# The last four half blocks of the down projection multiplied whole in float32

## The chip, the cores and the metric

The kernel runs as one program on the 8 cores of one Trainium2 chip. Cores 0 to 3 are one die, cores 4 to 7 the other. Every core computes 64 of the 512 tokens with all the weights; nothing is exchanged between cores. The metric is the device time in microseconds of the slowest core, lower is better. TensorE is called PE below (PEld is its weight load), VectorE is DVE, ScalarE is ACT, GpSimdE is POOL, SyncE is SP.

## The reference, cut to what matters

One decoder layer on x (512 tokens, 2048 wide), all in float32. The change touches the down projection, the last matmul of the second sub-layer; the second layer norm behind it ends the kernel.

```python
def conv_ffn(u, w_up, conv_w, conv_b, w_down):
    h = u @ w_up                              # 2048 -> 2 * 5632
    ...                                       # causal conv of width 3 over tokens
    a, g = jnp.split(y, 2, axis=-1)
    return (jax.nn.silu(g) * a) @ w_down      # 5632 -> 2048

x = layer_norm(ALPHA * x + (1.0 + g2) * conv_ffn(u, ...), ln2_g, ln2_b)
```

## The kernel before, in words

**Weights as a stream.** All weights come from HBM as blocks of 128 x 2048 float32 (1 MB), issued in order by SP into a ring of buffers (`ring`, and in the second sub-layer three more, `more`). A block has two halves of 128 x 1024. `HALVES` numbers them all in the order in which they are used; `raw_half(h)` is the float32 half in its ring buffer. The very last block is issued as two transfers of 512 KB, so that its first half can land before its second; the second counts on the semaphore `last_in`.

**High and low parts.** PE multiplies float32 inputs marked `fp32r` in a faster and less exact way. To keep the exactness, each half is split: ACT copies it into an fp32r buffer (`wH`, line 593, the high part), and DVE subtracts that from the raw half (`wL`, line 850, the low part). The step is called "prep". `low_ready(h)` is the semaphore on which PE waits for half h, and on which SP waits before it refills a ring buffer. The activations are split in the same way. In the trace, buffers 4 to 7 of `wH` and `wL` are called `wHmore` and `wLmore`.

**The down projection.** `w_down` is taken in 11 groups ("dn" 0 to 10) of 512 rows; each has 8 halves, and half `part` covers output columns `c = part // 2` (512 wide, PSUM bank 4 + c) and two of four row tiles. `prod` (128 x 4 x 64) is the product of the gate with the other branch, `vHL` its high and low parts side by side. A half costs four fp32r products with a moving side of 512 columns: twice `vHL` (128 columns, high and low at once) with the high weights, and twice the high part (64 columns) with the low weights. Rows 64 to 127 of the bank collect the share of the low activations.

**The order.** One list, `PLAN`, written by `make_plan`, gives the order of the steps, and each engine walks it and does its own part. Preps are put 4 halves ahead of the multiplication in the last group (`W_RING`), 6 in the rest of the second sub-layer. At the end of the list stand, with "dn 10":

- `mm` of the group's parts 0 to 7, numbered `tail` to `tail + 7`;
- `skip` 0 and 1 (behind part 0): two float32 products that put the residual into the banks of the result;
- `out` c (line 1070, DVE): multiplies the columns c with the gate row, behind parts 1, 3, 5 and 7;
- `fold` 0 to 3: float32 products (one for each `out`) that add the halves of `out` across partitions; fold 0 stands behind part 5, folds 1 to 3 behind part 7;
- `stats` and `final`: the layer norm (lines 1074 to 1113 on DVE) and the two output transfers (line 553).

A "warm" step on ACT (line 780) loads the table for the square root ahead of the last group's preps.

Of the kernel before, what the change touches and what calls it, by code (L numbers as in the profile page):

```python
# [31 lines left out]
T = 512  # L32
KT = D // P
TT = T // P
OWN = T // CORES
# [33 lines left out]
def weight_units():  # L69

    units = [("first", k, 1) for k in range(KT)]
    units += [("ka", j, 2) for j in range(FIRST_HEADS, AH)]
    units += [("q", g, 8) for g in range(5)]
    units += [("vg", h, 4) for h in range(GH)]
    units += [("va", h, 2) for h in range(AH)]
    units += [("wo", g, 8) for g in range(4)]
    for j in range(PAIRS):
        units += [("ua", j, 8), ("ug", j, 8)] + [("dn", j - 1, 8)] * (0 < j < PAIRS - 2)
    return units + [("dn", j, 8) for j in range(PAIRS - 3, PAIRS)]


LN_PIECES = 12
HALVES = [(what, i, part) for what, i, n in weight_units() for part in range(n)]
FIRST_HALF = {(what, i): h for h, (what, i, part) in reversed(list(enumerate(HALVES)))}
LAST_HALF = {(what, i): h for h, (what, i, part) in enumerate(HALVES)}

# [14 lines left out]
def make_plan():  # L101
# [177 lines left out]
    plan, split = [], 0  # L279
    for step, i in base:  # L280
        ahead = AHEAD if FIRST_HALF["ua", 0] <= i < tail else W_RING
        while step == "mm" and split < min((i + ahead) // 2 * 2, len(HALVES)):
            plan.append(("prep", split))
            split += 1
        plan.append((step, i))
# [6 lines left out]
def stream_blocks():  # L292

    blocks, seen = [], set()
    for step, i in PLAN:
        item = ("w", i // 2) if step == "prep" else (step, i)
        if step in ("prep", "ada", "x") and item not in seen:
            seen.add(item)
            blocks.append(item)
    return blocks  # L300
# [42 lines left out]
def build(nc, x_t, x_nat, c_in, pos_rows, w_first, w_stream, w_ada_t, w_gate, vec, tok_rows, span_win,  # L343
# [145 lines left out]
    def low_ready(h):  # L489
        return S["w_lo"], h + 1  # L490

    def block_ready(item):
        n = BLOCK_AT[item]
        return landed[SLOTS[n]], 16 * SLOT_COUNT[n]

    def raw_half(h):

        slot = ring[SLOTS[BLOCK_AT["w", h // 2]]]
        size = FIRST_W if HALVES[h][0] == "first" else HALF
        return slot[:, h % 2 * size:(h % 2 + 1) * size], size  # L500

    def split_half(h):
        return wH[W_SLOTS[h]], wL[W_SLOTS[h]]
# [19 lines left out]
    with nc.Block() as block:  # L523
# [46 lines left out]
        def _(act):  # L570
# [16 lines left out]
            for step, i in PLAN:  # L587
                if step == "prep":
                    raw, size = raw_half(i)
                    act.wait_ge(*((S["last_in"], 16) if i == len(HALVES) - 1 else block_ready(("w", i // 2))))  # L590
                    if W_BEFORE[i] is not None:
                        act.wait_ge(S["w_used"], W_BEFORE[i] + 1)
                    A_(split_half(i)[0][:, 0:size], raw, ACT.Copy).then_inc(S["w_hi"], 1)  # L593
# [559 lines left out]
        def _(pe):  # L1153
# [9 lines left out]
            def weights(h):  # L1163

                what, i, part = HALVES[h]
                hi, lo = split_half(h)
                last = None
                pe.wait_ge(*low_ready(h))
                if what == "first":

                    pe.wait_ge(S["ul_ready"], i + 1)
                    ends = (i == 0, i == KT - 1)
                    if i == 0:
                        pe.wait_ge(S["silu_c"], 1)
                    for b in range(GH + FIRST_HEADS):
                        cols = slice(b * P, (b + 1) * P)
                        three(bank(b), hi[:, cols], lo[:, cols], uH[:, i, :], uL[:, i, :], *ends)

                    cols = slice((GH + FIRST_HEADS) * P, FIRST_W)
                    last = three(bank(7, RANK), hi[:, cols], lo[:, cols], uH[:, i, :], uL[:, i, :], *ends)  # L1180
                elif what == "ka":
                    if part == 0:
                        pe.wait_ge(S["ka_ready"], i - FIRST_HEADS + 1)
                    for kk in range(8):
                        k = 8 * part + kk
                        cols = slice(kk * P, (kk + 1) * P)
                        last = three(bank(KA_BANK[i]), hi[:, cols], lo[:, cols], uH[:, k, :], uL[:, k, :],
                                     k == 0, k == KT - 1)
                elif what in ("q", "wo", "ua", "ug"):

                    aH, aL = {"q": (uwH, uwL), "wo": (oH, oL)}.get(what, (u2H, u2L))
                    b = Q_BANK[i] if what == "q" else Y_BANK[i] if what == "wo" else H_BANK[what == "ug"]
                    if part == 0:
                        if what == "q":
                            pe.wait_ge(S["uw_ready"], 2)
                            if i == 1:
                                pe.wait_ge(S["ka_ready"], 6)
                            elif i >= 2:
                                pe.wait_ge(S["q_ready"], i - 1)
                        elif what == "wo":  # L1200
                            pe.wait_ge(S["o_ready"], 1 if i < 2 else 2)
                        elif i:
                            pe.wait_ge(S["h_ready"], 2 * i - 1 + (what == "ug"))

                            if i >= 2:
                                pe.wait_ge(S["ln_ready"], min(2 * i - 3 + (what == "ug"), LN_PIECES))
                            if 2 * i - 3 + (what == "ug") > LN_PIECES:
                                pe.wait_ge(S["grow_ready"], min(2 * i + 1 + (what == "ug") - LN_PIECES, 8))
                        else:
                            pe.wait_ge(S["y_step"], 8)  # L1210
                    for kk in range(2):
                        k = 2 * part + kk
                        if what == "wo" and k % 4 == 0:
                            pe.wait_ge(S["ol_ready"], k // 4 + 1)
                        if what == "ua" and i == 0 and k % 4 == 0:
                            pe.wait_ge(S["u2l_ready"], k // 4 + 1)
                        cols = slice(kk * T, (kk + 1) * T)
                        last = three(bank(b, Q), aH[:, k, 0:Q], aL[:, k, 0:Q], hi[:, cols], lo[:, cols],
                                     k == 0, k == KT - 1)
                elif what == "vg":  # L1220

                    zH, zL = ZB[0]
                    rows = slice(i * Q, (i + 1) * Q)
                    if part == 0 and i == 0:
                        pe.wait_ge(S["biased"], AH)
                    pe.wait_ge(S["zl_ready"], 4 * part + 4)
                    at = ps[0:Q, VG_BANK + i // 2, i % 2 * DV:(i % 2 + 1) * DV]
                    for kk in range(4):
                        k = 4 * part + kk
                        cols = slice(kk * DV, (kk + 1) * DV)  # L1230
                        last = three(at, zH[:, k, rows], zL[:, k, rows], hi[:, cols], lo[:, cols], k == 0, k == KT - 1)
                elif what == "va":
                    g, r = 1 + i // 4, i % 4
                    zH, zL = ZB[g % 2]
                    rows = slice(r * Q, (r + 1) * Q)
                    if part == 0 and r == 0:
                        pe.wait_ge(S["pt_ready"], AH)
                    pe.wait_ge(S["zl_ready"], g * KT + 8 * part + 8)
                    at = ps[0:Q, VA_BANK + i // 4, r * P:(r + 1) * P]
                    for kk in range(8):  # L1240
                        k = 8 * part + kk
                        cols = slice(kk * P, (kk + 1) * P)
                        last = three(at, zH[:, k, rows], zL[:, k, rows], hi[:, cols], lo[:, cols], k == 0, k == KT - 1)
                else:

                    v = vHL[i % 2]
                    c, k0 = part // 2, part % 2 * 2
                    if part == 0:
                        pe.wait_ge(S["vl_ready"], i + 1)
                        if i == 0:  # L1250
                            pe.wait_ge(S["y_step"], 8)
                    for kk in range(2):
                        k = k0 + kk
                        cols = slice(kk * T, (kk + 1) * T)
                        mm(bank(DN_BANK + c), v[:, k, :], hi[:, cols], i == 0 and k == 0, False)
                        last = mm(bank(DN_BANK + c, OWN), v[:, k, 0:OWN], lo[:, cols], False,
                                  i == PAIRS - 1 and k == 3)
                last.then_inc(S["w_used"], 1)
# [338 lines left out]
```

## Time and profile before

| what | value |
|---|---|
| runs shown | 977.56, 981.63 and 977.18 us, median 977.56 |
| profiled execution, slowest core (3), first to last instruction | 964.0 us; its own device time is not shown beside it, the median of the runs is 13.6 us above this span |
| other cores' spans | 958.9 to 963.7 us |
| PE, DVE, ACT, POOL busy, of the span | 87%, 88%, 60%, 1% |
| mean rate of the transfers | 330 GB/s |

The trace has, for each core, when each instruction ran and what it waited for. PE's instructions overlap: a matmul's record lasts longer than the distance to the next one's start, so costs of PE are read from the distances between starts. A float32 product stands in the trace as two matmul records, an fp32r product as one.

### The profile page before, as it was taken

The numbers are of one execution on the slowest core, as the hardware profiler recorded it, in microseconds if no ns is written. First come the engines' busy times: TensorE is split into PE (matmuls) and PEld (weight loads), VectorE is DVE, ScalarE is ACT, GpSimd is POOL, SyncE is SP. The second block draws the span as 40 slices with busy tenths as digits, with TensorE's granted clock in tenths as the row PEclk, the third lists the DMA queues.
The fourth block names the chain that finished last, engine by engine and source line by source line (L and its number), as shares of the span: only waits on it lengthen the run. The fifth ranks groups of instructions, "written<-read, shape, count | busy, mean of one in ns | idle before, by whom it ended". The sixth has DMA issues, their size and how long they took to land.

```text
span 964.0 us, 10749 instructions; the slowest of 8 cores (958.9 to 964.0 us)
## 1 busy us (share of the span) xinstructions
PE 837.7 (87%) x3834; PEld 550.7 (57%) x3834; DVE 846.9 (88%) x1086; ACT 578.0 (60%) x828; POOL 11.3 (1%) x7
## 2 busy tenths in 40 slices
PE   2767868997898889979999799998987999989986
PEld 1545546784465467968875456554544555545553
DVE  7887888789999999988889889987989988878987
ACT  1311213545444554747676599786776877978873
POOL 0000000000000000000000000000004000000000
PEclk9998999998999999999999889999998999999998
DMA  8999999998999999999999999999999999999993
GB/s 274 329 332 328 343 339 342 341 336 293 335 343 346 318 343 332 330 343 342 329 335 343 344 325 338 344 336 324 346 349 331 339 348 346 330 348 345 341 335 127
DMA packets 46777, 317.88 MB, mean 330 GB/s; under 512 B 5283, under 2 KB 5605, under 8 KB 9856
## 3 DMA queue, kind: packets, MB, share of 16 engines
q1 hardware_dynamic: 45074, 311.32, 95.0%
q10 hardware_dynamic: 1651, 5.89, 2.1%
q8 instruction: 30, 0.49, 0.2%
q14 instruction: 22, 0.18, 0.1%
HBM read 316.40 MB, written 0.52 MB: 329 GB/s over the span
## 4 chain that ended last, share of the span: by engine, by line
DMA 45%; DVE 35%; PE 11%; ACT 5%; issue 4%; DVEq 0%; SPq 0%; ACTq 0%
DMA ring<-w_stream 19%; DMA more<-w_stream 15%; DVE wL L850 14%; PE ps L1155 11%; DMA ring<-w_ada_t 9%; DVE ring L858 8%; DVE wLmore L850 4%; ACT wH L593 3%; DMA ring<-w_first 1%; DVE zL L1034 1%; ACT u2f L795 1%; DVE kA L953 1%; DVE wsum L1000 0%; DMA vecs<-vec 0%; DVE tmp L949 0%
## 5 line engine op out<-in xcount | busy, mean ns | idle before, releaser
L850 DVE TENSOR_TENSOR wL<-ring,wH 128x1024 fp32r<-128x1024 f32 (+1 forms) x230 | 268.3, 1210 | 53.7 <-ACT wH L593 53.2
L593 ACT ACTIVATE wH<-ring 128x1024 fp32r<-128x1024 f32 (+1 forms) x230 | 230.7, 1044 | 110.2 <-DMA ring<-w_stream 98.0
L858 DVE CUSTOM_DVE_ANT_0 ring<-ring,csil 128x2048 f32<-128x2048 f32 x96 | 218.4, 2285 | 15.0 <-DMA ring<-w_ada_t 14.7
L1155 PE MATMUL ps<-uH,wH 128*128 128x512 f32 x208 | 89.1, 429 | 49.4 <-DVE uL L905 29.3
L850 DVE TENSOR_TENSOR wLmore<-ring,wHmore 128x1024 fp32r<-128x1024 f32 x68 | 85.2, 1299 | 7.9 <-ACT wHmore L593 7.7
L1155 PE MATMUL ps<-uL,wH 128*128 128x512 f32 x208 | 87.3, 420 | 0.0
L1155 PE MATMUL ps<-uH,wL 128*128 128x512 f32 x208 | 87.3, 420 | 0.0
L850 DVE TENSOR_TENSOR wLmore<-more,wHmore 128x1024 fp32r<-128x1024 f32 x64 | 75.1, 1217 | 6.7 <-ACT wHmore L593 6.7
L1155 PEld LDWEIGHTS ps<-uH,wH 128*128 128x128 f32 x208 | 41.0, 197 | 68.5 <-issue 35.0
L596 ACT ACTIVATE uH<-tmp,mod 128x512 fp32r<-128x512 f32 x16 | 11.6, 723 | 112.9 <-DVE tmp L900 112.9
L593 ACT ACTIVATE wHmore<-ring 128x1024 fp32r<-128x1024 f32 x68 | 68.5, 1058 | 15.3 <-DMA ring<-w_stream 14.2
L1155 PE MATMUL ps<-wHmore,u2H 128*66 128x512 f32 x176 | 72.1, 410 | 5.3 <-DVE wLmore L850 5.3
L1155 PE MATMUL ps<-wHmore,u2L 128*66 128x512 f32 x176 | 71.6, 407 | 0.0
L593 ACT ACTIVATE wHmore<-more 128x1024 fp32r<-128x1024 f32 x64 | 64.0, 1051 | 12.2 <-DMA more<-w_stream 12.0
L1155 PE MATMUL ps<-wH,u2H 128*66 128x512 f32 x176 | 70.0, 398 | 1.3 <-DVE wL L850 1.3
L1155 PE MATMUL ps<-wLmore,u2H 128*66 128x512 f32 x176 | 71.1, 404 | 0.0
L1155 PE MATMUL ps<-wH,u2L 128*66 128x512 f32 x176 | 70.4, 400 | 0.0
L1155 PE MATMUL ps<-wL,u2H 128*66 128x512 f32 x176 | 70.1, 398 | 0.0
L1155 PE MATMUL ps<-PT,xn 128*128 128x264 f32 x256 | 62.6, 393 | 0.3 <-ACT zt L707 0.3
L1155 PEld LDWEIGHTS ps<-PT,xn 128*128 128x128 f32 x256 | 48.1, 194 | 9.4 <-issue 1.6
L1155 PE MATMUL ps<-wH,zH 128*66 128x128 f32 (+1 forms) x192 | 47.1, 270 | 5.8 <-DVE wL L850 4.8
L1155 PEld LDWEIGHTS ps<-uH,wL 128*128 128x128 f32 x208 | 41.2, 198 | 11.3
(218 smaller groups left out, 1481.2 us busy)
## 6 DMA issues: line engine op xcount, KB each, us to landing
ring<-w_stream SPq DMA_DIRECT2D x140, 1024.0 KB, 15.8
ring<-w_ada_t SPq DMA_DIRECT2D x96, 1024.0 KB, 12.4
more<-w_stream SPq DMA_DIRECT2D x48, 1024.0 KB, 20.7
ring<-w_first SPq DMA_DIRECT2D x8, 912.0 KB, 13.6
xk<-x_t SPq DMA_DIRECT2D x16, 256.0 KB, 14.1
xn<-x_nat ACTq DMA_DIRECT2D x4, 1024.0 KB, 11.5
ring<-w_stream SPq DMA_DIRECT2D x2, 512.0 KB, 19.7
out<-outf SPq DMA_DIRECT2D x2, 256.0 KB, 2.1
```

Source lines behind the costliest of these rows:

```text
L593: A_(split_half(i)[0][:, 0:size], raw, ACT.Copy).then_inc(S["w_hi"], 1)
L596: A_(uH[:, i, :], tmp4[:, i % 2, :], ACT.Identity, bias=mod[:, SHIFT1 + i:SHIFT1 + i + 1])\
L795: A_(u2f[:, k, :], ps[:, UT_BANK[c % 2], f * Q:(f + 1) * Q], ACT.Identity, scale=lnA[:, 0, k:k + 1], bias=lnA[:, 1, k:k + 1]).then_inc(S[" ...
L850: V.tensor_tensor(lo[:, 0:size], raw, hi[:, 0:size].bitcast(F32), ALU.subtract)\
L858: V.tensor_tensor_reduce(out=slot[:], in0=slot[:], in1=csil[:], scale=1.0, scalar=0.0, op0=ALU.mult, op1=ALU.add, accum_out=mod[:, i:i + 1])\
L953: V.tensor_tensor(kA[:, i, :], t1, t2, ALU.add).then_inc(S["rot_step"], 1)
L1034: V.tensor_tensor(zL[:, k, :], zt[:, (i - 1) % 3, :], zH[:, k, :].bitcast(F32), ALU.subtract)\
L1155: return nc.tensor.matmul(out_, lhsT, rhs, start=first, stop=last, skip_group_check=True)
```

## The change

Two constants name the last four halves: `END_WHOLE = 4`, `SPLIT_END = len(HALVES) - 4`. They are parts 4 to 7 of dn 10, that is, output columns 1024 to 2047 for the last 512 rows. No prep is planned for them, so ACT's four copies and DVE's four subtractions are gone. PE waits for their transfers itself and multiplies the raw float32 half with the float32 `prod`: two float32 products for each half in place of four fp32r ones. The order in which the blocks are transferred stays the same.

```diff
@@ constants
+END_WHOLE = 4
+SPLIT_END = len(HALVES) - END_WHOLE
@@ make_plan
-        while step == "mm" and split < min((i + ahead) // 2 * 2, len(HALVES)):
+        while step == "mm" and split < min((i + ahead) // 2 * 2, SPLIT_END):
@@ stream_blocks
-        item = ("w", i // 2) if step == "prep" else (step, i)
-        if step in ("prep", "ada", "x") and item not in seen:
+        item = ("w", i // 2) if step == "prep" or step == "mm" and i >= SPLIT_END else (step, i)
+        if item[0] in ("w", "ada", "x") and item not in seen:
@@ ACT, step prep
-                    act.wait_ge(*((S["last_in"], 16) if i == len(HALVES) - 1 else block_ready(("w", i // 2))))
+                    act.wait_ge(*block_ready(("w", i // 2)))
@@ PE, weights(h)
-                hi, lo = split_half(h)
                 last = None
-                pe.wait_ge(*low_ready(h))
+                if h < SPLIT_END:
+                    hi, lo = split_half(h)
+                    pe.wait_ge(*low_ready(h))
...
                     v = vHL[i % 2]
                     c, k0 = part // 2, part % 2 * 2
+                    if h >= SPLIT_END:
+                        pe.wait_ge(*((S["last_in"], 16) if h == len(HALVES) - 1 else block_ready(("w", h // 2))))
+                        raw = raw_half(h)[0]
+                        for kk in range(2):
+                            last = mm(bank(DN_BANK + c, OWN), prod[:, k0 + kk, :], raw[:, kk * T:(kk + 1) * T], False,
+                                      k0 + kk == 3)
+                        last.then_inc(S["w_used"], 1)
+                        return
```

## Rows read from the trace of the kernel before

**Rows 1.** The cores: span and mean granted TensorE clock.

```profile
core 3: 964.0 us, clock 0.957
...
core 5: 963.0 us, clock 0.959
...
core 7: 963.7 us, clock 0.944
```

**Rows 2.** The page's chain that ended last, core 3: shares by engine.

```profile
DMA 45%; DVE 35%; PE 11%; ACT 5%; issue 4%; DVEq 0%; SPq 0%; ACTq 0%
```

**Rows 3.** Ends of the chains: cores 3, then 5 (start, us, engine, line).

```profile
943.25 13.36 PE ps L1155 x44
...
945.48 1.07 ACT wHmore L593
946.58 1.24 DVE wLmore L850
947.86 7.79 PE ps L1155 x24
```

**Rows 4.** Timeline, core 3: start, duration, engine, operation, idle before it.

```profile
944.27 1.88 PE L1155 MATMUL ps<-x,fold 128*128 128x512 f32 x4
...
946.43 3.92 ACT L593 ACTIVATE wHmore<-ring 128x1024 fp32r<-128x1024 f32 x4 [1.03 <-DMA ring<-w_stream]
...
947.53 2.36 DVE L850 TENSOR_TENSOR wLmore<-ring,wHmore 128x1024 fp32r<-128x1024 f32 x2 [0.67 <-ACT wHmore L593]
...
948.55 0.39 PE L1155 MATMUL ps<-wL,vHL 128*64 128x512 f32 x1
...
949.81 0.68 DVE L1070 TENSOR_TENSOR yHL<-ps,g2row 128x512 f32<-128x512 f32 x1
...
950.41 2.35 DVE L850 TENSOR_TENSOR wLmore<-ring,wHmore 128x1024 fp32r<-128x1024 f32 x2
...
953.61 0.40 PE L1155 MATMUL ps<-wLmore,vHL 128*64 128x512 f32 x1
...
953.85 2.74 PE L1155 MATMUL ps<-yHL,fold 128*128 128x512 f32 x6
954.12 0.69 DVE L1070 TENSOR_TENSOR yHL<-ps,g2row 128x512 f32<-128x512 f32 x1 [0.16 <-PE ps L1155]
```

**Rows 5.** Core 3's last two weight transfers, by line: starts, time to landing.

```profile
L547 SPq DMA_DIRECT2D ring<-w_stream x1: 328/328/328, 928.4 to 928.4; - x1
...
DMA to landing us min/median/max: 19.3/19.3/19.3
...
L548 SPq DMA_DIRECT2D ring<-w_stream x1: 643/643/643, 928.8 to 928.8; - x1
...
DMA to landing us min/median/max: 20.1/20.1/20.1
```

**Rows 6.** Timeline, core 3: a float32 product (two records) with 66 stationary columns.

```profile
314.42 1.02 PE L1155 MATMUL ps<-kA,qa 128*66 128x512 f32 x2
```

**Rows 7.** Timeline of core 7.

```profile
941.74 0.58 PE L1155 MATMUL ps<-wH,vHL 128*128 128x512 f32 x1 [1.80 <-DVE wL L850]
...
943.40 2.89 PE L1155 MATMUL ps<-x,fold 128*128 128x512 f32 x4
945.54 3.91 ACT L593 ACTIVATE wHmore<-ring 128x1024 fp32r<-128x1024 f32 x4 [1.70 <-DMA ring<-w_stream]
...
948.93 0.40 PE L1155 MATMUL ps<-wHmore,vHL 128*128 128x512 f32 x1
...
950.79 1.02 PE L1155 MATMUL ps<-yHL,fold 128*128 128x512 f32 x2
...
953.51 2.74 PE L1155 MATMUL ps<-yHL,fold 128*128 128x512 f32 x6
```

**Rows 8.** Core 7 in stretches: busy by engine, then granted clock, transfers.

```profile
942.00:944.00 2.00, 2.00 (x5) 1.23 (x4) 1.89 (x2) 1.84 (x2) 0.00 (x0) 0.50 0.95 240
...
946.00:948.00 2.00, 2.00 (x9) 1.29 (x8) 1.37 (x2) 2.00 (x3) 0.00 (x0) 1.00 0.09 35
```

## Prediction

> **What bounds the kernel now.** I looked first at the cores' spans [rows 1]. Cores 3 and 7 are last, 964.0 and 963.7 us; core 5 follows at 963.0 and the other five lie lower. As the change touches only the end, the slowest core after it is one of those that are late now, unless the cost differs much between cores. Next, the shares of the chain [rows 2]: over the whole kernel transfers (45%) and DVE's subtractions (most of DVE's 35%) set the time and PE has 11%. That average would say that taking splits away from ACT and DVE helps. But the change acts only behind the last transfers, so the end of the chain matters [rows 3]. On core 3 it is a stretch of PE, 13.4 us from 943.25 on. On core 5 it goes landing, ACT's copy, DVE's subtraction, then PE for 7.8 us. PE is last in both, and from the copy on the two cores do the same work at nearly the same pace.
>
> The timeline of core 3 shows what paces that stretch [rows 4]. Call F the start of the last three folds, 953.85. The block of parts 4 and 5 has landed by 946.43, when ACT starts its four copies. DVE's low parts run 947.53 to 949.89, `out` 0 at 949.81 is in their way, and the low parts of 6 and 7 run 950.41 to 952.76. PE is through with part 3 at 948.55 + 0.23 = 948.78. From there to F are 5.07 us. So two things end nearly together: DVE's low parts, and PE's own work. How much of the 5.07 is PE's work is the first term.
>
> **A half block of fp32r.** On core 7, parts 4 and 5, eight products, run without a gap from 948.93 to 950.79 [rows 7]: 1.86 / 8 = 0.232 us each. Sixteen products, parts 4 to 7, are 3.72 us.
>
> **A float32 product.** Here two records. The six records of folds 1 to 3 take 2.74 us and one lasts 0.59 by itself (the two-record product in rows 6: 1.02 us, so 1.02 - 0.43 = 0.59): (2.74 - 0.59) / 5 = 0.43 us from one to the next. The skips give the same, (1.88 - 0.59) / 3 = 0.43 [rows 4]. That is 0.86 us a product. These have 128 stationary columns, the new ones 64. The nearest row in shape is a score product with 66 stationary columns and 512 moving [rows 6], also 0.43 between its records, so stationary width does not change it. Fold 0 is one product, 0.86 us.
>
> Before, then: 3.72 + 0.86 = 4.58 of 5.07 us is PE's work on core 3 and 0.49 us is waiting for low parts. On core 7, PE reaches part 4 only at 948.93 and F is 953.51, 4.58 us later: no waiting at all [rows 7].
>
> **What is removed.** Four copies on ACT (3.92 us together) and four subtractions on DVE (2.36 + 2.35 us) [rows 4]. They are the last preps of the plan; no prep stands behind them. ACT has nothing else there until the square root of the layer norm, so its copies are worth nothing. DVE's `out` 0 to 2 come forward, but fold 0 stands behind part 5 on PE and folds 1 to 3 behind part 7, so that gains nothing either. What the removal can give is exactly PE's waiting: 0.49 us on core 3, 0 on core 7. Nothing before part 4 moves: every earlier prep, transfer and ring wait is as it was, and the last two blocks have no successor in the ring that would be released earlier.
>
> **What is added.** Eight float32 products for sixteen of fp32r: 8 x 0.86 - 3.72 = 6.88 - 3.72 = +3.16 us on PE. Their weight loads (64 columns) overlap the product before, as in the folds, whose records keep the 0.43 distance with loads between. The bounds for this term: from below, if a whole product cost only one record, 8 x 0.43 - 3.72 = -0.28 us; from above, if nothing overlapped and each of the 16 records took its full 0.59 us, 9.44 - 3.72 = +5.7 us. I take the middle figure, since both float32 rows with a 512 wide moving side show it, at 66 and at 128 columns.
>
> By the Trainium skill (FP8 and Floating Point Precision, TensorE Precision Notes) true float32 takes 4 passes through the array; if each pass cost this kernel's 0.232 us, a product would be an estimated 0.93 and the added term 3.7 us rather than 3.16. The rows here show 0.86, and I go by them.
>
> **The new waits.** PE now waits for transfers. Parts 4 and 5: landed by 946.43 on core 3, PE comes at 948.78. The last block's halves land at 928.4 + 19.3 = 947.7 and 928.8 + 20.1 = 948.9 [rows 5]; PE wants them at 948.78 + 4 x 0.86 + 0.86 = 953.1 and 954.8. All hidden by PE's own queue, with at least 2.3 us to spare; on core 7, 948.93 - 945.54 = 3.4 us for parts 4 and 5 [rows 7]. If that cover were gone, only folds stand behind, and the wait would go one to one into the time.
>
> **The sum.** After: F = end of part 3 + 8 x 0.86 + 0.86 = + 7.74 us. Core 3: 948.78 + 7.74 = 956.52, +2.67 us on 953.85. Core 7: 948.93 + 7.74 = 956.67, +3.16 on 953.51. Behind F nothing changes: `out` 3 starts 0.27 us behind F, because the last product of either kind ends 0.16 us behind F (953.61 + 0.40; and F - 0.43 + 0.59), and fold 3 at F + 1.7 hides it. So the spans become 964.0 + 2.7 = 966.7 and 963.7 + 3.2 = 966.9. Core 5 can't pass them: its bound of waiting is not smaller than 0, so at most 963.0 + 3.16 = 966.2. Slowest core: 966.8, which is 2.8 us more than 964.0. The median of the runs lies 13.6 us above that span, outside of what the change touches: 977.56 + 2.8 = 980.4 us, 0.3% slower. About 0.5% (4.9 us) is what a measurement of this kernel can tell from no change.
>
> **The rivals.**
> - *PE at half clock in the new stretch* (slower). On core 7, PE sat idle for 1.80 us up to 941.74 [rows 7]; in 942 to 944 the granted clock was 0.50, the lower of the two levels, 1.2 GHz, and in 946 to 948 it was 1.00 again [rows 8]. In between the skips took 2.89 us, not the 1.88 of core 3. If that hit parts 4 to 7, a float32 product would cost 1.72 us: all eight, +6.9 on top, 987.3 us. It decides (beyond +4.9 us) from 2.1 / 0.86 = 2.4 products at the low level, some 4.2 us of it. For it: the idle time ahead of part 0 stays, and the low stretch may begin later. Against: by part 4 it was over, and from part 0 on PE has no gap left. A low stretch as long as core 7's (941.74 to 946 at most, 4.3 us) wholly on the new products costs 2.1 us: 982.5. Weight loads that don't overlap (the upper bound: +5.7 - 0.49 = 5.2 us, 982.8) belong here. 8 in 100.
> - *The dense work itself lowers the clock* (slower). All cores now run PE without a pause in the last stretch. If the clock were cut for that, at the one lower level that the rows have, it is again 987.3. Against: core 7 ran parts 1 to 7 without a pause, and parts 4 and 5 at full clock [rows 7, 8]. 1 in 100. The Trainium skill (TensorE: Matmul & The Clock Gate, its warning on the peak-current limiter) says that a die goes to 13/16 of the clock when three of its cores run dense matmuls; on 7.74 us that would be an estimated 1.8 us, 982.2. No such level stands in these rows.
> - *The landing sets the end* (no change). If PE came to part 4 before its block landed, F would be landing + 7.74, against copy start + 7.42 now (953.85 - 946.43): +0.3 us, 977.9. Against: PE comes 2.3 us and 3.4 us behind the landing on the two last cores. 6 in 100.
> - *The subtractions were the bound, float32 is cheap* (a little faster). With the lower bound of a product, -0.28 - 0.49 = -0.8 us, 976.8. More isn't to be had, as PE's work in front is unchanged. Against: all three float32 rows. 6 in 100.
> - Forecast, PE bound with 0.43 us for each record: 75 in 100, between +2.0 and +3.2 us by how much waiting each core had. The last 4 in 100 are for a shift of the whole kernel by its transfers, in either direction.
>
> **Numbers.** 980.4 us. Low end: the landing case, 977.9, less the 0.4 us by which the lowest run shown lies under the median: 977.5. High end: a low clock stretch of core 7's length on the new products, 982.5, with 0.9 us for the spread of runs: 983.4. Slower by over 0.5% needs one of the first two rivals in full or runs shifted up: 0.11. Faster by over 0.5% has no mechanism here, only a shift: 0.03. Within 0.5%: 0.86.
>
> **What would show it.** In the trace after: 16 records `raw,prod` at 0.43 us on PE and no gap from part 0 to the last fold; F 7.7 us behind part 3; `out` 0 to 2 early and far apart from F; DVE and ACT idle; the last block landed some 5 us before PE takes it. Wrong would be: records at 0.59 or 0.86; PE waiting for a transfer; or the part before part 4 shifted between cores by more than 3 us, which would have nothing to do with the change.

## The result and the profile after

The changed kernel took 983.3 us in the median of 12 runs, the kernel before 977.64 in 12. The ratio is 1.0042, with a 95% interval of 1.0022 to 1.0062: 4.1 us slower, between 2.2 and 6.1. It leaves out executions in which a whole die ran slower (one of the twelve above, 999.6 us) and is not the quotient of the two medians, which is 1.0058. In a second set on one chip it was 1.0023 (1.0001 to 1.0044). The forecast was 980.4 us, which is +2.8, with 977.5 to 983.4 as its range; the median lies only 0.1 us inside its upper end.

The profiled execution has 985.77 us of device time; its slowest core is core 3 again. The cores (span and mean granted clock):

```profile
core 2: 980.6 us, clock 0.924
core 3: 984.0 us, clock 0.930
core 4: 970.1 us, clock 0.951
...
core 7: 975.5 us, clock 0.946
```

The two profiles differ by 20.0 us on core 3, and most of it has nothing to do with the change. The last block is issued at 928.4 before [rows 5] and at 944.4 after (first line below, the transfer's line as in rows 5), with the same list of instructions ahead of it. From that issue to the end are 35.6 us before and 39.6 after: 4.0 us belong to the tail. Most of that is one piece of PE's work, as the end of the chain shows (start, us, engine, line), against 13.36 us for the same 44 records in [rows 3]. That is +3.36. The other 0.6 us lie between the issue and part 0 (14.8 us before, 15.4 after), where the change has no step.

```profile
L549 SPq DMA_DIRECT2D ring<-w_stream x1: 328/328/328, 944.4 to 944.4; - x1
```

```profile
959.86 16.72 PE ps L1157 x44
```

The timeline of core 3 (start, duration, engine, line, operation, idle before it) answers to [rows 4]; the lines of DVE stand between those of PE:

```profile
960.91 1.88 PE L1157 MATMUL ps<-x,fold 128*128 128x512 f32 x4
...
963.84 0.69 DVE L1072 TENSOR_TENSOR yHL<-ps,g2row 128x512 f32<-128x512 f32 x1 [0.61 <-PE ps L1157]
...
965.19 0.40 PE L1157 MATMUL ps<-wL,vHL 128*64 128x512 f32 x1
965.51 3.65 PE L1157 MATMUL ps<-ring,prod 128*64 128x512 f32 x8
965.69 0.69 DVE L1072 TENSOR_TENSOR yHL<-ps,g2row 128x512 f32<-128x512 f32 x1 [1.16 <-PE ps L1157]
969.09 1.12 PE L1157 MATMUL ps<-yHL,fold 128*128 128x512 f32 x2
969.27 0.69 DVE L1072 TENSOR_TENSOR yHL<-ps,g2row 128x512 f32<-128x512 f32 x1 [2.89 <-PE ps L1157]
970.15 3.65 PE L1157 MATMUL ps<-ring,prod 128*64 128x512 f32 x8
973.72 2.84 PE L1157 MATMUL ps<-yHL,fold 128*128 128x512 f32 x6
973.90 0.69 DVE L1072 TENSOR_TENSOR yHL<-ps,g2row 128x512 f32<-128x512 f32 x1 [3.94 <-PE ps L1157]
```

DVE now waits for PE before every `out`, up to 3.94 us; before, it was busy with low parts ahead of the first three. F, the start of the last three folds, is 973.72. The products of part 3 end their turn at 965.19 + 0.23 = 965.42, so from part 3 to F are 8.30 us (before 5.07, forecast 7.74).

Three yardsticks are used below. None depends on how quickly the execution got to its tail.

- From the issue of the last block to F. Before: 25.3 to 26.0 us on seven cores, 27.4 on core 7 with its low clock, mean 25.8. After: 28.6 to 29.7, mean 29.2. The difference is 3.4 us, but 0.5 of it lies ahead of part 0 (mean 14.9 before, 15.4 after), where other kernels of the series vary as much: 15.0 in e3, 15.1 in e10.
- From part 0's first product to F. Before: 10.6 on core 3, 10.4 to 11.2 on seven cores (mean 10.8), 11.8 on core 7 with its low clock. After: 13.86, on core 3 as on all the others within 0.05. The tail's own difference is so 3.0 us on the mean of the seven, 3.3 on core 3.
- From the first float32 record to F. After: 8.21 us.

### The profile page after: what moved, and what is told of

Same layout as the page of the kernel before. It is cut to its first block, busy times and chain, and to the rows that moved or that the text cites. A ratio compares the mean times of both kernels' runs of the same rounds, so it can differ in the third digit from the quotient of the medians.

```text
span 984.0 us, 10737 instructions; the slowest of 8 cores (970.1 to 984.0 us)
## 1 busy us (share of the span) xinstructions
PE 859.2 (87%) x3834; PEld 563.4 (57%) x3834; DVE 844.0 (86%) x1082; ACT 575.0 (58%) x824; POOL 11.4 (1%) x7
## 4 chain that ended last, share of the span: by engine, by line
DMA 45%; DVE 28%; PE 19%; ACT 4%; issue 3%; DVEq 0%; SPq 0%; ACTq 0%
PE ps L1157 19%; DMA ring<-w_stream 18%; DMA more<-w_stream 15%; DVE wL L852 11%; DMA ring<-w_ada_t 9%; DVE ring L860 6%; DVE wLmore L852 4%; ACT wH L595 2%; DMA ring<-w_first 1%; DVE zL L1036 1%; ACT u2f L797 1%; DMA vecs<-vec 0%; DVE wsum L1002 0%; DVE kA L955 0%; DVE tmp L951 0%
## 5 line engine op out<-in xcount | busy, mean ns | idle before, releaser
L860 DVE CUSTOM_DVE_ANT_0 ring<-ring,csil 128x2048 f32<-128x2048 f32 x96 | 218.5, 2286 | 14.8 <-DMA ring<-w_ada_t 14.1
L1157 PE MATMUL ps<-uH,wH 128*128 128x512 f32 x208 | 92.0, 442 | 50.1 <-DVE uL L907 30.4
L1157 PE MATMUL ps<-uH,wL 128*128 128x512 f32 x208 | 90.7, 436 | 0.0
L1157 PE MATMUL ps<-uL,wH 128*128 128x512 f32 x208 | 90.0, 433 | 0.0
L852 DVE TENSOR_TENSOR wLmore<-ring,wHmore 128x1024 fp32r<-128x1024 f32 x64 | 80.5, 1307 | 8.5 <-ACT wHmore L595 8.3
L1157 PEld LDWEIGHTS ps<-uH,wH 128*128 128x128 f32 x208 | 43.4, 209 | 69.9 <-issue 36.1
L595 ACT ACTIVATE wHmore<-ring 128x1024 fp32r<-128x1024 f32 x64 | 64.5, 1057 | 16.2 <-DMA ring<-w_stream 15.7
L1157 PEld LDWEIGHTS ps<-uL,wH 128*128 128x128 f32 x208 | 43.4, 209 | 12.1 <-issue 0.2
```

Of the source, the lines that this page charges most:

```text
L852: V.tensor_tensor(lo[:, 0:size], raw, hi[:, 0:size].bitcast(F32), ALU.subtract)\
L860: V.tensor_tensor_reduce(out=slot[:], in0=slot[:], in1=csil[:], scale=1.0, scalar=0.0, op0=ALU.mult, op1=ALU.add, accum_out=mod[:, i:i + 1])\
L1157: return nc.tensor.matmul(out_, lhsT, rhs, start=first, stop=last, skip_group_check=True)
```

## The experiments

Theory 1 is the prediction's: PE's own products in the last four halves are the cost. Theory 2 is that the products are hidden, and the changed plan, with its landing waits on PE and its missing preps, costs the time. Three sets were timed, each on one chip, so a ratio is always against runs of the kernel before on the same chip (977.9 us for e1 to e4, 972.9 for e5 to e8, 972.5 for e9 to e11).

**e1, the changed kernel again.**

> The changed kernel again, as the yardstick of this set. Both theories: ratio to the kernel before 1.002 to 1.006. In the trace, from the end of part 3 to the last three folds 8.3 us on every core (before: 4.6 to 5.1).

Measured: ratio 1.0023 (1.0001 to 1.0044); from issue to F 28.8 to 29.4 us; first float32 record to F 8.21 (8.2 on every core).

**e2, the float32 products alone.** All preps stay.

```diff
                     c, k0 = part // 2, part % 2 * 2
+                    if h >= len(HALVES) - END_WHOLE:
+                        raw = raw_half(h)[0]
+                        for kk in range(2):
+                            last = mm(bank(DN_BANK + c, OWN), prod[:, k0 + kk, :], raw[:, kk * T:(kk + 1) * T], False,
+                                      k0 + kk == 3)
+                        last.then_inc(S["w_used"], 1)
+                        return
```

> The float32 products alone: the four preps on ACT and DVE stay and PE still waits for the low parts, only what it multiplies changes. Theory 1 (PE's products are the whole cost): as the changed kernel, 8.1 to 8.4 us from the end of part 3 to the last folds, ratio 1.002 to 1.006. Theory 2 (the products are hidden, the cost comes from the changed plan: landing waits on PE, missing preps, other transfers): ratio 1.000 and at most 5.5 us there.

Measured: ratio 1.0031 (1.0010 to 1.0053); from issue to F 29.1 to 29.8 us, mean 29.4, where the changed kernel has 29.2. On core 3 (timeline, PE and one line of DVE):

```profile
964.96 3.65 PE L1156 MATMUL ps<-ring,prod 128*64 128x512 f32 x8
...
966.34 2.35 DVE L851 TENSOR_TENSOR wLmore<-ring,wHmore 128x1024 fp32r<-128x1024 f32 x2
...
969.59 3.65 PE L1156 MATMUL ps<-ring,prod 128*64 128x512 f32 x8
973.17 2.84 PE L1156 MATMUL ps<-yHL,fold 128*128 128x512 f32 x6
```

DVE makes the low parts of 6 and 7 from 966.34 to 968.69, and PE takes part 6 at 969.59. The preps are there and cost nothing, so leaving them out wins nothing behind the float32 products. Only on three cores was part 4 later, by up to 0.8 us, behind the low part for which PE still waited. The whole cost is there without the changed plan.

**e3, the removal alone.** PE waits for the landings, but multiplies the split buffers as they are, so the weights of these halves are left out.

```diff
-                        raw = raw_half(h)[0]
+                        hi, lo = split_half(h)
                         for kk in range(2):
-                            last = mm(bank(DN_BANK + c, OWN), prod[:, k0 + kk, :], raw[:, kk * T:(kk + 1) * T], False,
-                                      k0 + kk == 3)
+                            k = k0 + kk
+                            cols = slice(kk * T, (kk + 1) * T)
+                            mm(bank(DN_BANK + c), v[:, k, :], hi[:, cols], False, False)
+                            last = mm(bank(DN_BANK + c, OWN), v[:, k, 0:OWN], lo[:, cols], False, k == 3)
```

> The removal alone: no preps for the last four halves, PE waits for the landings as in the changed kernel, but multiplies sixteen fp32r products from the split buffers as it finds them, so the weights of these halves are left out. Theory 1: only PE's waiting goes: 4.6 to 5.0 us from the end of part 3 to the last folds, ratio 0.9995 (0.998 to 1.001). Theory 2: ratio 1.002 to 1.006, as in the changed kernel. A third reading, that the subtractions were the bound, wants 3 us less than before, ratio 0.997.

Measured: ratio 1.0003 (0.9980 to 1.0025); from issue to F 24.7 to 25.7 us, mean 25.1. Core 4, the latest:

```profile
955.90 0.49 PE L1157 MATMUL ps<-wH,vHL 128*128 128x512 f32 x1 [1.39 <-DVE wL L852]
...
961.20 0.40 PE L1157 MATMUL ps<-wL,vHL 128*64 128x512 f32 x1
961.43 0.39 PE L1157 MATMUL ps<-wHmore,vHL 128*128 128x512 f32 x1
...
966.01 2.74 PE L1157 MATMUL ps<-yHL,fold 128*128 128x512 f32 x6
```

From part 4's first product to F are 4.58 us, the 3.72 + 0.86 of the prediction, with no wait at the landings. From part 0 to F are 10.11. The gain from the removal is what the prediction allowed, 0.5 us on core 3's measure (10.60 before). Against the other cores of the first profile it is 0.3 to 1.1 us, by how long each had waited.

**e4, the changed kernel with the skips ahead of part 0.**

```diff
-    at(tail, ("skip", 0), ("skip", 1))
+    at(tail - 1, ("skip", 0), ("skip", 1))
```

> The changed kernel with the two skip products put ahead of part 0, where PE idles 1 to 1.8 us for a low part. Theory 1 (PE is the bound from part 0 to the end): 1.0 to 1.7 us come back from the first product of part 0 to the last folds (13.9 to about 12.2 us, counted from part 0), ratio to before 1.001 to 1.004. If something else than PE paced the tail of the changed kernel, the last folds would start no earlier against part 0's landing, and PE would show a gap instead.

Measured: ratio 1.0040 (1.0017 to 1.0062). From issue to F: 27.5 to 28.9 us on six cores (mean 28.0, so 1.2 less than in the changed kernel), but 30.6 on cores 6 and 7. Of the 1.2 us, 0.5 lie ahead of part 0; from part 0 to F the six have 12.9 to 13.4 us, mean 13.1, which is 0.75 less than 13.86 and short of the 1.0 to 1.7 expected. Two things stood in the way. On core 4 the moved work opened a wait for the low parts of parts 2 and 3, whose block lands later:

```profile
959.74 0.50 PE L1157 MATMUL ps<-wH,vHL 128*128 128x512 f32 x1 [0.55 <-DVE wL L852]
```

And on cores 6 and 7 the granted clock was lower in the whole tail. Core 7, one window (busy times by engine, then clock, DMA share, rate), and its float32 records:

```profile
962.00:964.00 2.00, 2.00 (x5) 0.34 (x2) 0.69 (x1) 0.00 (x0) 0.00 (x0) 0.81 0.00 0
```

```profile
958.63 4.42 PE L1157 MATMUL ps<-ring,prod 128*64 128x512 f32 x8
...
968.61 3.44 PE L1157 MATMUL ps<-yHL,fold 128*128 128x512 f32 x6
```

From the first float32 record to F are 9.98 us, not 8.21. On six cores the tail gets shorter when PE's work is moved, as theory 1 wants, but by about half of the 1.7 us moved, for PE then meets low parts that aren't ready. The measured time didn't get shorter.

**e5, the kernel before again.**

> The kernel before under a label of its own: how far apart two sets of the same kernel lie, and a second profile of it beside the first, whose 964.0 us looked short. Ratio 1.000 within 0.002 either way. From the issue of the last block to the last three folds 25.3 to 26.0 us, as in the first profile's cores without a low clock (changed kernel: 28.6 to 29.7). If the first profile was only a quick execution, the issue of the last block now comes some 10 us later than its 923 to 928.

Measured: ratio 1.0001 (0.9986 to 1.0016). The last block is issued at 924 to 937 us, on this quicker chip. From issue to F there are three kinds of core:

| cores | from issue to F | part 0's first product to F | why |
|---|---|---|---|
| 0, 1 | 26.3, 25.3 us | | as in the first profile |
| 2 to 5 | 26.3 to 26.9 us | 11.7 (core 4) | granted clock 0.81 in the tail |
| 6, 7 | 23.0 us | 10.13 (core 6) | the block had landed before ACT came to it |

Core 6 (PE):

```profile
949.66 0.50 PE L1155 MATMUL ps<-wH,vHL 128*128 128x512 f32 x1 [0.50 <-DVE wL L850]
...
959.79 1.45 PE L1155 MATMUL ps<-yHL,fold 128*128 128x512 f32 x3
```

Core 6 was the slowest core (970.1 us). From part 0 on PE is without a gap there; 10.13 us is e3's figure. On such a core the change would cost all of 13.86 - 10.13 = 3.7 us, for there is no waiting to give back.

**e6, the kernel before with the skips ahead of part 0.** The edit of e4, in the kernel before.

> The kernel before with the two skip products ahead of part 0. Theory 1 says that in the kernel before PE and DVE end the tail nearly together, so PE's 1.7 us are not to be had: DVE's low parts hold the last folds at copy start of parts 4 to 7 + 7.4 us. From the issue of the last block to the last folds 25.0 to 25.6 us, 0 to 0.5 less, ratio 1.000 (0.998 to 1.002). If PE alone paced the tail before, 1.0 to 1.5 us less.

Measured: ratio 1.0014 (0.9990 to 1.0039). From issue to F 22.4 to 26.3 us. The three kinds of core of e5 are here in another mixture, so the whole range doesn't tell 0.5 us. Kind by kind it does: cores 2 and 3, whose block had landed before ACT came to it, have 22.5 us against 23.0 on cores 6 and 7 of e5. That is 0.5 less for 1.7 us of PE's work moved, the upper end of theory 1's 0 to 0.5 and less than the 1.0 to 1.5 that a tail paced by PE alone would give. Whole times did not get shorter.

**e7, only the last two half blocks whole.** `END_WHOLE = 2`.

> Only the last two half blocks whole. Theory 1 (cost by the half block on PE): 4 x 0.86 for 8 x 0.232 us is +1.6, some 0.3 for weight loads that don't overlap, less the 0.5 of waiting: from issue to the last folds 26.8 to 27.3 us, against 25.6 before and 29.1 with four. Ratio 1.001 (0.999 to 1.003). If the cost were a fixed one of the changed plan, it would stay at 29.

Measured: ratio 1.0015 (0.9979 to 1.0051). From issue to F 27.3, 27.3, 27.6 and 27.6 us on cores 0, 1, 6 and 7; 29.2 and 29.3 on cores 2 and 3, whose clock was 0.81; 25.7 and 24.8 on cores 4 and 5, where part 0 did not wait for its landing. On the first four it lies between before and the changed kernel, up to 0.3 us above what was expected. Core 0:

```profile
952.50 3.65 PE L1157 MATMUL ps<-ring,prod 128*64 128x512 f32 x8
956.08 1.12 PE L1157 MATMUL ps<-yHL,fold 128*128 128x512 f32 x2
```

Four products take 3.58 us. So in the trace the cost goes by the half block, not by the plan; the ratio's interval is too wide to say so.

**e8, all eight half blocks of the group whole.** `END_WHOLE = 8`, and PE waits for `prod` ahead of part 0.

> All eight half blocks of the last group whole; PE starts part 0 at its landing, 2.3 us earlier than behind a copy and a subtraction, and not behind the table load. Theory 1: four more halves at +0.8 us each are +3.2, less up to 2.3 to 3.5 us by the earlier start: from issue to the last folds 28.7 to 30.2 us, ratio 1.002 to 1.006. A cost of more than 31 us would say that PE's whole products also stretch each other or the clock falls.

Measured: ratio 1.0085 (1.0064 to 1.0106), 8.3 us and not the 2 to 6 expected; from issue to F 29.4 to 31.3 us, mean 30.2. The tail against the landing came out at the top of the expectation; the time did not. Core 4, one of the two latest (979.0 us; core 5 had 979.4):

```profile
951.46 1.93 PE L1157 MATMUL ps<-ring,prod 128*64 128x512 f32 x4
953.32 1.98 PE L1157 MATMUL ps<-x,fold 128*128 128x512 f32 x4
955.23 8.80 PE L1157 MATMUL ps<-ring,prod 128*64 128x512 f32 x20
963.96 1.13 PE L1157 MATMUL ps<-yHL,fold 128*128 128x512 f32 x2
965.02 3.65 PE L1157 MATMUL ps<-ring,prod 128*64 128x512 f32 x8
968.60 1.98 PE L1157 MATMUL ps<-yHL,fold 128*128 128x512 f32 x4
```

From part 0 to F are 17.14 us, as on all eight cores, against 10.13 on e5's core 6: +7.0, or 0.7% of 972.9, inside the interval (from the issue it is 29.4 against 23.0, +6.4). On cores 3 and 7 the tail against the issue passed the 31 us that I had named as a sign of stretched products or a lower clock (31.3 and 31.2); it was neither, as the records are 0.43 apart there too, but part 0 began later, 14.1 and 14.2 us behind the issue. The earlier start that I had counted against the cost is large only on cores that wait for the landing. Cores 4 and 5 come to part 0 late, because PE, ACT and DVE are behind, and then every float32 product counts in full. My expectation had priced the waiting cores, and the slowest core decides.

**e9, the sixteen float32 records in one piece.**

```diff
-    at(tail + 5, ("fold", 0))
...
-    base += [("fold", 1), ("out", 3), ...
+    base += [("fold", 0), ("fold", 1), ("out", 3), ...
...
-                        pe.wait_ge(*((S["last_in"], 16) if h == len(HALVES) - 1 else block_ready(("w", h // 2))))
+                        if h == SPLIT_END:
+                            pe.wait_ge(*block_ready(("w", h // 2)))
+                            pe.wait_ge(*block_ready(("w", h // 2 + 1)))
+                            pe.wait_ge(S["last_in"], 16)
```

> The changed kernel, but PE waits for all landings once ahead of part 4 and fold 0 stands behind part 7, so that the sixteen float32 records run in one piece. In the changed kernel 8.21 us lie between the first of them and the last three folds, 0.47 more than 8 x 0.86 + 0.86. Theory 1a (the excess sits where PE meets a wait between parts, 0.1 to 0.2 us each time, because the next weight load isn't done ahead): 16 records and fold 0 take 7.8 to 8.0 us up to the last three folds. Theory 1b (it is the float32 products' own): still 8.2. The whole ratio is as the changed kernel's, 1.002 to 1.005.

Measured: ratio 1.0038 (1.0025 to 1.0051). Core 3, the latest:

```profile
954.91 7.08 PE L1156 MATMUL ps<-ring,prod 128*64 128x512 f32 x16
961.92 3.70 PE L1156 MATMUL ps<-yHL,fold 128*128 128x512 f32 x8
```

Sixteen records take 7.01 us, 6.88 + 0.13. The eight records of the folds take 3.70 us, of which the last six are 5 x 0.43 + 0.59 = 2.74, so fold 0 takes 0.96 and the last three folds start 7.97 us behind the first of the sixteen (7.94 to 7.97 on all cores), against 8.21. That is inside what theory 1a wants and not 1b's 8.2: the excess is not the float32 products' own.

Its place is not where theory 1a puts it, though. Twenty records in one row of e8 (955.23) run 0.43 apart from the second on, and within them PE passes the waits for the next blocks ahead of parts 2 and 4. Nor is there anything extra at the wait for `last_in` ahead of part 7 in the changed kernel. What is left are the changes between the half blocks' products and a skip or a fold: three between part 4 and F in the changed kernel, one in e9, which so wins 0.24 us. There the weight load is not ahead. In the changed kernel (core 3, PE's loads) each load starts with the record before its own, and the fold's only with the fold, 0.52 us behind the last record's start at 973.20:

```profile
972.77 0.14 PEld L1157 LDWEIGHTS ps<-ring,prod 128*64 128x64 f32 x1 [0.29 <-issue]
973.72 0.30 PEld L1157 LDWEIGHTS ps<-yHL,fold 128*128 128x128 f32 x2 [0.81 <-issue]
```

Behind fp32r products the same fold keeps its pace (row 953.85 of [rows 4], 0.23 behind the product before it). Ahead of part 4, where fp32r products give way to float32 ones and both have 64 stationary columns, 0.1 us is lost as well. What it is in the change that holds the load back, its wait, the other tensor or the number of columns, was not tried.

Waiting for the last landing ahead of part 4 cost four of the cores 0.4 to 0.7 us.

**e10, one float32 product for each half.** `for kk in range(1, 2)` in place of `range(2)`; half of the rows of the last four halves are left out.

> The changed kernel with one float32 product for each of the last four halves in place of two; half of their rows are left out of the sum. Theory 1: 4 x 0.86 = 3.4 us go, 8.21 becomes 4.8 us from the first of them to the last folds, and the tail is 0.3 to 0.8 us shorter than before's in cores that wait for landings; ratio 0.9995 (0.997 to 1.002). A cost that is not PE's products (landing waits on PE, the changed plan) would stay at 1.002 and more.

Measured: ratio 1.0009 (0.9992 to 1.0026). The latest core, 1:

```profile
953.21 1.93 PE L1157 MATMUL ps<-ring,prod 128*64 128x512 f32 x4
955.07 1.12 PE L1157 MATMUL ps<-yHL,fold 128*128 128x512 f32 x2
...
956.13 1.93 PE L1157 MATMUL ps<-ring,prod 128*64 128x512 f32 x4
957.99 2.84 PE L1157 MATMUL ps<-yHL,fold 128*128 128x512 f32 x6
```

4.78 us in place of 8.21: four products fewer, 3.43 us. From issue to F 25.2 to 26.2 us, mean 25.5, 0.3 less than in the first profile of before (which is of another set; 0.1 less without its core 7). All else of the change is in this kernel, and its time can't be told from before's.

**e11, the kernel before with a rearranged tail.** The best version that the figures of the tail suggest.

```diff
-    at(tail - 5, ("warm", 0))
-    at(tail, ("skip", 0), ("skip", 1))
+    at(tail - 1, ("skip", 0), ("skip", 1))
     for c in range(3):
-        at(tail + 2 * c + 2, ("out", c))
+        at(tail + 2 * c + 1 + (c > 0), ("out", c))
+    at(tail + 6, ("warm", 0))
```

> The kernel before with three steps of the tail moved: the skips ahead of part 0, out 0 into DVE's idle time ahead of the low parts of 4 and 5, and the table load behind the last copies. Theory 1 with the two bounds named in the prediction (PE's work and DVE's low parts): both get shorter, by 1.7 and by 0.68 us, so the last folds come 0.5 to 0.7 us earlier against the issue of the last block, ratio 0.9993 (0.998 to 1.001). If only one of the two were moved nothing would be won.

Measured: ratio 0.9991 (0.9981 to 1.0001): no difference that the interval separates from none, and from issue to F a mean of 25.6 us, 0.2 less than the first profile's and not the 0.5 to 0.7 expected. On core 1 `out` 0 fits into DVE's idle time, and yet F comes only 953.69 - 946.43 = 7.26 us behind the start of the last copies, 0.16 less than before's 7.42:

```profile
946.43 3.92 ACT L593 ACTIVATE wHmore<-ring 128x1024 fp32r<-128x1024 f32 x4 [1.04 <-DMA ring<-w_stream]
946.75 0.68 DVE L1070 TENSOR_TENSOR yHL<-ps,g2row 128x512 f32<-128x512 f32 x1
...
947.53 4.63 DVE L850 TENSOR_TENSOR wLmore<-ring,wHmore 128x1024 fp32r<-128x1024 f32 x4
...
948.81 0.50 PE L1155 MATMUL ps<-wHmore,vHL 128*128 128x512 f32 x1 [0.72 <-DVE wLmore L850]
```

I had overlooked a third bound. PE can't start part 4 before its low part, at 948.81, and from there its own 4.58 us and the small losses at waits lead to 953.69.

## Why the prediction was right, and where a term was off

- *What bounds the tail.* Right. Products alone (e2) cost as much as the whole change, the removal alone (e3) nothing, half of the products (e10) nothing that can be measured, eight halves (e8) more, and in each trace the cost is the distance between the starts of PE's records.
- *Price of a float32 product.* Right: 0.43 us a record, also with 64 stationary columns (4.78 against 8.21 us for four products fewer is 0.86 each). The Trainium skill's 4 passes (FP8 and Floating Point Precision, TensorE Precision Notes) would have given an estimated 0.93 at the pace of this kernel's fp32r products; the rows show 0.86. That the added term of that estimate, 3.7 us, meets the measured one below is chance, as the rest of it sits between the products and not in them.
- *Weight loads overlap: the term that was mis-sized.* I took 7.74 us from part 3 to F, all records 0.43 apart. It was 8.30. The 0.56 us are 0.1 ahead of part 4 and 0.47 between there and F, at the changes between the new products and the folds, where the load does not overlap. The added term is therefore not 3.16 but 3.7 us. e9 has one such change in place of three and won 0.24.
- *What the removal gives.* Right in size, 0.5 us on core 3; and right that it is 0 where PE never waited (core 7 before, core 6 in e5). The prediction read these two cores alone; others had waited up to 1.1 us.
- *Behind F nothing changes.* Nearly: from F to the end are 10.24 us on core 3, before 10.14, and 0.2 more on the mean of all cores. The second record of the first of the last three folds comes 0.1 us late, the same loss at a change.
- *New waits hidden.* Right: PE is never idle for a landing in the tails shown of the changed kernel; `out` 0 to 2 came early and won nothing.
- *The sum.* +2.8 us forecast. On core 3, for which it was worked out, PE's last piece grew by 3.36 us (13.36 to 16.72): +2.67 as forecast, 0.56 for the mis-sized term, 0.1 behind F. On the mean of the cores, core 7 of before left out, it is 3.0 up to F and 0.2 behind. That is 0.33 to 0.34%, within both intervals of the changed kernel (0.22 to 0.62% and 0.01 to 0.44%). The median of 983.3 is 5.7 us up, and that it fell inside the range is in part luck: the upper end had been set by a stretch at half clock that never came. What lifted it is very likely the cut clock of the last section, which six of the eleven executions counted had on two or four cores: their median is 985.1, that of the other five 981.1.
- *The base of the sum.* I had put 13.6 us "above this span", outside of what the change touches. It is not a fixed part around a span: in the profiled execution of the changed kernel it is 985.77 - 984.0 = 1.8 us. In the other profiles it is 1.8 to 2.3 us. The first profile of before was simply a quick execution. The difference was still safe to use, as it was taken within one profile.
- *Which core is last.* Wrong in general. Cores 3 and 7 are not late by nature; in the second profile of before the slowest is core 6, in e1 core 1, in e8 core 5. That it was core 3 in the profile after is luck.
- *Rivals.* The half clock did not fall on the new products in any profile. The cut to 13/16, named beside the second rival with its 1 in 100, did occur: outside the tail in the changed kernel's profile, and in the tail in those of e4, e5 and e7. No such level stood in my rows, and I took that for more than it was. But the kernel before has it too, so it is no cost of the change. The landing case and the cheap product fell with e2 and e10.

## What to carry to other kernels

A half block moved from "split, then cheap products" to "whole, but dear products" takes work from the engines with slack at the end and gives it to the one that has none. Before such a trade, count the last engine's own work between two fixed points of the tail and what it waits there: only the wait (0.5 us on core 3, 0.3 to 1.1 on the cores that had one) is to be had, and on cores that never wait it is nothing. Price the added work for the core that arrives late, since that one sets the time, and add 0.1 to 0.2 us for each change between float32 products of the weights and a fold or skip.

## What the runs showed of the hardware

The granted clock has a third value besides 1.00 and 0.50. In the changed kernel's profile it was about 0.81 for part of the first sub-layer on cores 2 and 3 alone, which are also the two longest spans of the profile (980.6 and 984.0 us). Core 3, then core 4 of the same execution, in the same window:

```profile
180.00:220.00 40.00, 40.00 (x152) 33.20 (x151) 32.77 (x31) 22.39 (x23) 0.00 (x0) 0.80 1.00 340
```

```profile
180.00:220.00 40.00, 40.00 (x173) 32.15 (x172) 33.39 (x33) 23.47 (x26) 0.00 (x0) 1.00 1.00 339
```

PE is busy all of the 40 us in both and gets through 152 records in the one, 173 in the other. In this window the change has altered nothing, and in the first profile of before core 3's clock was 1.00 in it. In e1 it was cores 0 and 1, in e2 cores 2 and 3, in e4 cores 4 to 7, each time in neighbouring pairs; on the chip of e5 all cores' mean clocks are lower, 0.90 to 0.94. The Trainium skill (TensorE: Matmul & The Clock Gate, the warning on the peak-current limiter) names 13/16 of the clock for a whole die when three of its cores run dense matmuls. The value agrees; that it takes a whole die does not agree with the profile after, where cores 0 and 1 had 0.949 and 0.947 in the mean beside 0.924 and 0.930 on cores 2 and 3. When it falls on the tail, float32 products get dearer by nearly the same factor, 1.22 for 1 / 0.81 = 1.23: 9.98 for 8.21 us in e4, and 4.35 for 3.58 in e7 on core 2.

It makes up much of the spread between executions. A core whose mean clock is under 0.935 marks it: in the executions on the chip of e1 only five of 360 such means lie from 0.935 to 0.942.

| executions on the chip of e1, counted as in the ratio | no core under 0.935 | some cores under 0.935 |
|---|---|---|
| kernel before, 33 | 23, median 977.0 us | 10, median 980.9 us |
| changed kernel (e1), 12 | 9, median 981.1 us | 3, median 983.6 us |

In all 13 on the right the slowest core is one of those. The change does not bring the cut about, as the kernel before has it about as often, and without it the changed kernel is still slower, by 3.9 us in the mean (95% interval 2.6 to 5.2). What sets which pair it takes was not tried and stays open.
